# Attention maxima folded into the query operand through a DRAM row instead of through a second turning of the queries

**Profile.** The page is one execution under the profiler, slowest core; times in us unless marked ns, Lnnn a source line. Parts: engine busy times, 40 slices in busy tenths (PEclk is TensorE's granted clock), DMA queues, the critical chain, the costliest instruction groups (busy, mean ns, idle before and its releaser), DMA issues. The chain is left out here.

```text
span 2259.2 us, 29209 instructions
## 1 busy us (share of the span) xinstructions
PE 2053.9 (91%) x10801; PEld 1440.5 (64%) x10801; DVE 1391.6 (62%) x2320; ACT 867.4 (38%) x1804; POOL 942.3 (42%) x498
## 2 busy tenths in 40 slices
PE   3899999879999999979938999998799999999798
PEld 1688988645555555538717889886455555555386
DVE  1777200496788788877508772004967887888774
ACT  1532311533555555442115223115345555554421
POOL 0311210134888788840003113102358887887400
PEclk8999999988999999989969999999899999999899
DMA  7332321100001111023374323211101101110343
GB/s 282 130 108 73 89 77 54 36 24 26 19 18 26 27 20 20 15 104 120 107 272 131 112 73 91 79 46 36 42 11 20 20 21 27 20 20 14 112 119 105
DMA packets 188759, 154.99 MB, mean 69 GB/s; under 512 B 125181, under 2 KB 152257, under 8 KB 186561
## 3 DMA queue, kind: packets, MB, share of 16 engines
q1 hardware_dynamic: 185424, 152.56, 22.3%
q10 hardware_dynamic: 3184, 0.47, 0.1%
HBM read 114.58 MB, written 38.42 MB: 68 GB/s over the span
## 5 line engine op out<-in xcount | busy, mean ns | idle before, releaser
L1188 POOL TENSOR_TENSOR prob_sums<-prob_sums,probs 128x1024 f32<-128x1024 f32 x246 | 586.4, 2384 | 72.2 <-ACT probs L1353 43.8
L1353 ACT ACTIVATE probs<-scores 128x512 f32<-128x512 f32 x672 | 360.8, 604 | 374.5 <-PE scores L1246 158.6
L567 POOL TENSOR_TENSOR w_lo<-w_stage,w_hi 128x512 fp32r<-128x512 f32 (+2 forms) x112 | 132.2, 1211 | 758.9 <-ACT w_hi L477 758.8
L1404 DVE TENSOR_REDUCE neg_max_parts<-work 128x1 f32<-128x512 f32 (+1 forms) x640 | 395.9, 684 | 67.4 <-PE work L1226 62.0
L418 PE MATMUL z_acc<-w_hi,h_hi 128*128 128x512 f32 (+1 forms) x640 | 238.5, 373 | 13.1 <-DVE h_lo L586 10.8
L418 PE MATMUL z_acc<-w_lo,h_hi 128*128 128x512 f32 (+1 forms) x640 | 235.6, 368 | 0.0
L418 PE MATMUL z_acc<-w_hi,h_lo 128*128 128x512 f32 (+1 forms) x640 | 235.4, 368 | 0.0
L675 DVE SCALAR_TENSOR_TENSOR oc<-h_tr,oc 128x512 f32<-128x512 f32 x10 | 6.4, 692 | 331.1 <-ACT oc L525 331.1
L418 PE MATMUL z_acc<-h_hi,w_hi 128*128 128x512 f32 (+1 forms) x480 | 173.3, 361 | 0.0
L418 PE MATMUL z_acc<-h_hi,w_lo 128*128 128x512 f32 (+1 forms) x480 | 172.4, 359 | 0.0
L418 PE MATMUL z_acc<-h_lo,w_hi 128*128 128x512 f32 (+1 forms) x480 | 172.1, 359 | 0.0
(11 more groups left out here) (239 smaller groups left out, 3687.3 us busy)
## 6 DMA issues: line engine op xcount, KB each, us to landing
w_stage<-in_w_in SPq DMA_DIRECT2D x80, 256.0 KB, 3.0
mod_w<-in_w_mod SPq DMA_DIRECT2D x16, 1024.0 KB, 14.6
z_scratch<-z_out SPq DMA_DIRECT2D x60, 256.0 KB, 2.0
cv<-u_scratch SPq DMA_DIRECT2D x20, 512.0 KB, 6.3
mod_w<-in_w_mod SPq DMA_DIRECT2D x16, 512.0 KB, 21.1
u_scratch<-z_out SPq DMA_DIRECT2D x32, 256.0 KB, 2.0
out_y_sample<-y_tiles SPq DMA_DIRECT2D x16, 512.0 KB, 5.1
q_rawA<-z_scratch SPq DMA_DIRECT2D x16, 320.0 KB, 4.2
```

Source lines behind the costliest of these rows:

```text
L567: pool.tensor_tensor(w_lo[:, n % RING, 0:cols], stage[:, n % STAGES, 0:cols], w_hi[:, n % RING, 0:cols].bitcast(F32), ALU.subtract).then_i ...
L1188: ins = pool.tensor_tensor(a, a, pr[:, n % NPB, :], ALU.add)
L1353: act.activation(pr[:, n % NPB, c * NB:(c + 1) * NB], sc[m % SCORE_BANKS][:, :], ACT.Exp, scale=SCALE[u]).then_inc(s["a_exp"], 1)
L1404: dve.tensor_reduce(dst, src, AX_X, ALU.max, negate=True).then_inc(s["a_wkdve"], 1)
```

**Old kernel.**

| what | us |
|---|---|
| median of 3 runs (lowest to highest) | 2261.11 (2258.74 to 2262.06) |
| profiled execution, span | 2259.2 |
| PE busy in it | 2053.9 (91%) |
| DVE busy | 1391.6 (62%) |
| POOL busy | 942.3 (42%) |
| ACT busy | 867.4 (38%) |

**Reference program.**

```python
s = jnp.einsum('bkgqd,bksd->bkgqs', qb, k).astype(jnp.float32) * scale      # A
p = jax.nn.softmax(s, axis=-1).astype(v.dtype)
return jnp.einsum('bkgqs,bksd->bkgqd', p, v)
...
a = jax.nn.softmax(s1, axis=-1) - lam32 * jax.nn.softmax(s2, axis=-1)       # B
return jnp.einsum('bhqs,bhsd->bhqd', a.astype(v.dtype), v)
```

**Patch.** The second turning of the queries and ACT's copies of it are gone (`PREP` 30 becomes 27). DVE writes the negated maxima to a tile of their own, `neg_max`. For each of three groups of tiles (sample tiles 0 to 3, 4 to 7, the prompt) SP stores the columns to DRAM, element by element in token order, waits for the store, and loads them back as one row of the query operand. The first scores of a unit wait for the first row, those of its second half for the second, those from the middle on for the third. The order of the maxima is changed, so that tiles 0 to 3 are finished first. In A the rounded keys are copied to both halves of the partitions in place of the rounded queries being stacked twice, and ACT copies the rounded queries from `qT` to `qT2` in the middle of the unit before; B uses `qT` itself.

```diff
 UNITS = 2 * A_HEADS
-PREP = 30
+PREP = 27
+ROW_TILES = 4
+SECOND_Q_AT = 4, 6, 7
 PREP_Q, PREP_MAX, PREP_LAST = 3, 6, 27
...
             act.copy(ks[:, :, 0:w], k[:, :, :])
-        act.copy(qs[:, :, w:2 * w], q[:, :, :])
     else:
...
     k_lo = ks[:, :, w:2 * w] if u == "A" else ks[:, :, 2 * w:3 * w]
-    q_lo = att["qst2"][:, :, 0:w] if u == "A" else qs[:, :, w:2 * w]
+    q_lo = qs[:, :, w:2 * w]
     if fresh(u, h):
...
-        v, kst, qst, qst2 = att["v"], att["kst"], att["qst"], att["qst2"]
+        v, kst, qst = att["v"], att["kst"], att["qst"]
...
         qT = {u: sb(f"qT{u}", [P, TOK], F32R) for u in (A, B)}
-        qT2 = {u: sb(f"qT2{u}", [P, TOK], F32R) for u in (A, B)}
+        qT2 = sb("qTA2", [P, TOK], F32R)
+        mst = sb("neg_max", [P, 2, T], F32R)
         pr = sb("probs", [P, NPB, DEC_SEQ])
...
         block = ctx.enter_context(nc.Block())
-        m_cols = {A: qst2[:, :, HEAD_DIM], B: qst[B][:, :, 3 * B_QK]}
+        m_row0 = {A: HEAD_DIM, B: 3 * B_QK}
+        m_cols = {u: mst[:, x, :] for x, u in enumerate((A, B))}
+        m_rows = {A: qT2, B: qT[B]}
...
+        max_parts = []
+        for t0 in range(0, TS, ROW_TILES):
+            max_parts += [((t, c), [(t, c * NB, NB)]) for t in range(t0, t0 + ROW_TILES) for c in range(2)]
+            max_parts += [((t, 2), [(t, 2 * NB, SEQ), (t + 1, 2 * NB, SEQ)]) for t in range(t0, t0 + ROW_TILES, 2)]
+        max_parts.append(((TS, 2), [(TS, KT_S * P, SEQ), (TS + 1, KT_S * P, SEQ)]))
+        row_groups = [slice(t0, t0 + ROW_TILES) for t0 in range(0, TS, ROW_TILES)] + [slice(TS, T)]
...
+            def max_row(p):
+                u, h = of_unit(p)
+                for g, tiles in enumerate(row_groups):
+                    if g < 2:
+                        sp.wait_ge(s["a_nm"], 2 * p + g + 1)
+                    else:
+                        wait_read(sp, prep_use(p, PREP - 1))
+                    cols = slice(tiles.start * P, tiles.stop * P)
+                    sp.dma_start(io["Ms"][p % 2:p % 2 + 1, cols].rearrange("a (t p) -> p (a t)", p=P), m_cols[u][:, tiles].bitcast(F32), allow_slow_non_contiguous=True
+                                 ).then_inc(s["a_mstore"], 16)
+                    sp.wait_ge(s["a_mstore"], 16 * (3 * p + g + 1))
+                    sp.dma_start(m_rows[u][m_row0[u]:m_row0[u] + 1, cols].bitcast(F32), io["Ms"][p % 2:p % 2 + 1, cols]
+                                 ).then_inc(s[f"a_mrow{g}"], 16)
...
-            for p in range(UNITS - 2):
+            max_row(0)
+            for p in range(UNITS - 1):
+                if p == UNITS - 2:
+                    max_row(p + 1)
+                    break
...
+                max_row(p + 1)
...
                     pe.wait_ge(s[f"a_split{u}"], h + 1)
-                if i == PREP_LAST:
-                    pe.wait_ge(s["a_nm"], p + 1)
...
                                        start=True, stop=True)
-                elif i < PREP_MAX or i >= PREP_LAST:
-                    g = i - (PREP_Q if i < PREP_MAX else PREP_LAST)
-                    src = qst2 if u == A and i >= PREP_LAST else qst[u]
+                elif i < PREP_MAX:
+                    g = i - PREP_Q
                     for t in range(4 * g, min(4 * g + 4, T)):
-                        mm = pe.matmul(bank[:, (t - 4 * g) * P:(t - 4 * g + 1) * P], src[:, t, :], per["ident_r"][:, :],
+                        mm = pe.matmul(bank[:, (t - 4 * g) * P:(t - 4 * g + 1) * P], qst[u][:, t, :], per["ident_r"][:, :],
                                        start=True, stop=True)
...
                     m, rows = i - PREP_MAX, P if u == A else 3 * B_QK
-                    if m < 2 * TS:
-                        parts = [(m // 2, (m % 2) * NB, NB)]
-                    else:
-                        q0 = 2 * (m - 2 * TS)
-                        keys0 = 2 * NB if q0 < TS else KT_S * P
-                        parts = [(q0, keys0, SEQ), (q0 + 1, keys0, SEQ)]
-                    for x, (t, k0, n) in enumerate(parts):
+                    for x, (t, k0, n) in enumerate(max_parts[m][1]):
                         mm = pe.matmul(bank[:, x * SEQ:x * SEQ + n], qT[u][0:rows, tile_rows(t)], kT[u][0:rows, k0:k0 + n],
...
                     pe.wait_ge(s["a_exp"], m - SCORE_BANKS + 1)
+                if i == 0:
+                    pe.wait_ge(s[f"a_mrow{c}"], 16 * (p + 1))
+                if i == MIDDLE and c == 0:
+                    pe.wait_ge(s["a_mrow2"], 16 * (p + 1))
                 if i == 0 and c == 0:
                     wait_read(pe, prep_use(p, PREP - 1))
+                if u == A and i == 0 and c == 0:
+                    pe.wait_ge(s["a_qhi2"], 3 * (h + 1))
                 bank = sc[m % SCORE_BANKS]
...
                         pe.matmul(out, kT[u][:, keys], qT[u][:, q], start=True, stop=False)
-                        mm = pe.matmul(out, kT2[:, keys], qT2[u][:, q], start=False, stop=True)
+                        mm = pe.matmul(out, kT2[:, keys], qT2[:, q], start=False, stop=True)
                     else:
-                        mm = pe.matmul(out, kT[u][:, keys], qT2[u][:, q], start=True, stop=True)
+                        mm = pe.matmul(out, kT[u][:, keys], qT[u][:, q], start=True, stop=True)
                 mm.then_inc(s["a_scores"], 1)
...
                     weigh(p, i)
-                pieces(nxt, PREP_LAST, PREP - PREP_LAST)
                 if nxt == UNITS:
...
                 bank = wk[prep_use(p, i) % WORK_BANKS]
-                if i < PREP_Q:
-                    cols = slice(i * NB, (i + 1) * NB)
+                cols = slice(i * NB, (i + 1) * NB)
+                if u == A:
+                    act.copy(kT[u][0:HEAD_DIM, cols], bank[0:HEAD_DIM, :])
+                    act.copy(kT[u][HEAD_DIM:P, cols], bank[0:HEAD_DIM, :])
+                    ins = act.copy(kT2[0:HEAD_DIM, cols], bank[HEAD_DIM:P, :])
+                else:
                     ins = act.copy(kT[u][:, cols], bank[:, :])
-                    if u == A:
-                        ins = act.copy(kT2[0:HEAD_DIM, cols], bank[0:HEAD_DIM, :])
-                else:
-                    g = i - PREP_LAST
-                    cols = slice(g * NB, min((g + 1) * NB, TOK))
-                    ins = act.copy(qT2[u][:, cols], bank[:, 0:cols.stop - cols.start])
                 ins.then_inc(s["a_wkact"], 1)
+            def second_q(p, g):
+                cols = slice(g * NB, min((g + 1) * NB, TOK))
+                wait_read(act, prep_use(p, PREP_Q + g))
+                act.copy(qT2[0:HEAD_DIM, cols], qT[A][0:HEAD_DIM, cols]).then_inc(s["a_qhi2"], 1)
...
                                     stand(nxt, x)
-                        if i == LAST:
-                            for x in range(PREP_LAST, PREP):
-                                stand(nxt, x)
+                        if i in SECOND_Q_AT and of_unit(nxt)[0] == A:
+                            second_q(nxt, SECOND_Q_AT.index(i))
                     if p == NORM_AT[1] and i == MIDDLE:
...
-            for i in range(PREP):
-                if i < PREP_Q or i >= PREP_LAST:
-                    stand(0, i)
+            for i in range(PREP_Q):
+                stand(0, i)
+            for g in range(PREP_MAX - PREP_Q):
+                second_q(0, g)
             for p in range(UNITS):
...
                     dve.wait_ge(s["a_work"], worked(p, i))
-                    if m < 2 * TS:
-                        dst, src = nmx[:, m // 2, m % 2:m % 2 + 1], bank[:, :]
+                    (t, part), pieces = max_parts[m]
+                    if part < 2:
+                        dst, src = nmx[:, t, part:part + 1], bank[:, :]
                     else:
-                        q0 = 2 * (m - 2 * TS)
-                        dst = nmx[:, q0:q0 + 2, 2] if q0 < TS else m_cols[u][:, TS:T]
+                        dst = nmx[:, t:t + 2, 2] if t < TS else m_cols[u][:, TS:T]
                         src = bank[:, :].rearrange("p (t n) -> p t n", t=2)
                     dve.tensor_reduce(dst, src, AX_X, ALU.max, negate=True).then_inc(s["a_wkdve"], 1)
-                wait_read(dve, prep_use(p, PREP_LAST - 1))
-                dve.tensor_reduce(m_cols[u][:, 0:TS], nmx[:, 0:TS, :], AX_X, ALU.min).then_inc(s["a_nm"], 1)
+                    if t == TS or part < 2 or (t + 2) % ROW_TILES:
+                        continue
+                    wait_read(dve, prep_use(p, i))
+                    tiles = row_groups[t // ROW_TILES]
+                    dve.tensor_reduce(m_cols[u][:, tiles], nmx[:, tiles, :], AX_X, ALU.min).then_inc(s["a_nm"], 1)
...
-            dve.memset(kT2[HEAD_DIM:, :].bitcast(F32), 0.0).then_inc(s["a_out"], 1)
-            dve.wait_ge(s["a_out"], 1)
-            dve.memset(kT2[HEAD_DIM:HEAD_DIM + 2, :].bitcast(F32), 1.0)
+            dve.memset(qT2[HEAD_DIM:, :].bitcast(F32), 0.0).then_inc(s["a_zero"], 1)
+            dve.memset(qT[B][3 * B_QK:, :].bitcast(F32), 0.0).then_inc(s["a_zero"], 1)
+            dve.wait_ge(s["a_zero"], 2)
+            dve.sem_inc(s["a_out"], 1)
```

(16 more changed lines are left out.)

**Outcome.** Run time went up by 15.0%.

The changed kernel takes 2600.16 us (median of 4 runs, 2595.88 to 2600.97) against 2261.59 us before: ratio 1.1496, 95% interval 1.1482 to 1.151, some 339 us slower. From the page of the changed kernel: instructions and busy times, the clock that PE was granted in 40 slices, and the two lines of first scores, which now wait for a DMA.

The account below looks back on a forecast made before the run. PE, busy for 91% of the span, was taken to bound attention. Turning removed -22 us, late second scores +8, uncovered heads of both layers +5: -9 us in sum, forecast 2252 us, range 2238 to 2290.

Parts of the forecast that it names:

- This term of its sum: Store of 512 single elements of the maxima to DRAM, estimated at 2.8 us within the 5.3 us store-and-load path.
- The round trip: Store 2.8 us, load 2.0, semaphores and issue 0.5: 5.3 us from last maxima to second row, half a microsecond late in A.
- The slower case that the prediction allowed for: Slow single-element stores: 7.5 us instead of 5.3, second scores 2.2 us later, about 2300 us; slower by over 0.2% had 0.28.
- The gain: Second turning removed at unit ends: 16 A ends at 1.27 us, 14 B ends at 0.15, about 22 us saved.
- ACT's changes: Changes to ACT's work, claimed with DVE's to be off the path; no term in the sum.
- The direction: Whole kernel forecast faster, by -9 us; faster by over 0.2% had chance 0.58, within 0.2% 0.14.
- The 8 us that the prediction had: At A ends the second row comes half a microsecond late for second scores: 16 x 0.5 = 8 us lost.

**Why the prediction was wrong.**

**The main cause.** The changed kernel took 2600.2 us against 2261.6 before, because the store of the negated maxima, 512 single 4-byte elements laid side by side in DRAM, lands only after 8.8 us. The prediction had put it at 2.8 us, from small transfers that land in 1.9 to 2.7, all with pieces of 128 bytes or more. This term of its sum failed. With the same 512 elements written 64 bytes apart the store landed in 1.8 us and the kernel took 2248.7 us; with the bytes packed in pieces of 16 it landed in 1.4 us and the kernel took 2249.7 us. So 350 us hang on where the elements lie. In the slow store the packets are through 1.3 us after the issue, and the other 7.3 us pass with the DMA engines empty; in the packed one 0.4 us pass after the last packet. What happens in that time no trace shows, only that the store's time falls from 8.8 over 3.9, 2.5 and 1.7 us as the distance of the elements goes from 4 over 8 and 16 to 32 bytes.

The Trainium skill, page "DMA: Bandwidth & Descriptors", section "Specifications", says that transfers below 512 B make the DMA engine read, modify and write. All pieces compared here are below that, and stores of the same 512 pieces of 4 bytes took 1.8 us 64 bytes apart and 8.8 us side by side, so by these runs the price hangs on the neighbours and not on the size alone. The Trainium skill, same page, section "Anatomy of one DMA — SWDGE (gpsimd) path", puts the fixed cost of a DMA issued from GpSimd at about 2.0 us, nearly constant, and most of it down to the receipt of the target memory. The stores here are issued by SP, and what they spend after the last packet is not constant: 7.3 of 8.6 us in the slow one, 0.4 of 1.4 in the packed one. The measurement decides.

**The round trip.** The prediction had 5.3 us between the last maxima and the second scores, and so half a microsecond of waiting at the end of an A unit and none at the end of a B unit. It was 13.3 us and 14.1 us, and PE waited 7.6 us and 7.5 us. Beside the store two smaller terms were missed. SP takes its waits in order, so the second store is issued 1.6 us (end of A) or 2.3 us (end of B) late, behind the first; issuing it at once brought the kernel to 2503.8 us. And the load took 3.2 us with the next store of neighbouring elements issued 0.3 us behind it, while with well-spaced stores a load was through in 1.3 us (issued at 523.99, scores at 525.32); that the store behind it is the reason was not tested.

**The clock.** The prediction counted waits only. After the wait at the end of an A unit PE worked 8 us at a granted clock of 0.50, the 1.2 GHz level; after the one at the end of a B unit it was 0.50 for the first 5 us. With 30 matmuls whose results are thrown away put into each wait, the clock stayed at 1.00 and the kernel took 2502.2 us instead of 2600.2. For one pair of units, an A and a B, the 21.29 us between the kernel before and the changed one divide so: -1.40 for the turning, +14.75 for the chain that nothing covers (70.73 with the clock held, less 55.98 without the DMAs), +7.94 for the clock (78.67 less 70.73). These are differences from one kernel to the next, so they add up by construction. With the matmuls in the wait the chain was also shorter by 1.7 us a pair, so 6.2 to 7.9 us are the clock's. Over the whole kernel the chain costs 256 us (2502.2 less 2246.1) and the clock at most 98. The slower case that the prediction allowed for, a round trip of 7.5 us and about 2300 us, was too low for the same reason, and because its round trip was itself 6 us short.

**The gain.** The prediction had the second turning removed at 1.27 us for an A end and 0.15 for a B end, 22 us in all. For the pair measured this was right: without the DMAs it is 1.40 us shorter, all of it in the A unit, 22.4 us over 16. In the second half of a layer it is 1.2 us, and there the B unit gains 0.6 us of it (26.1 instead of 26.7), more than the 0.15 of the prediction.

**Off the path.** The prediction put ACT's changes at nothing. In the one B unit a layer in which fresh A keys are prepared in the middle of attention, ACT makes three copies of each piece of keys instead of two, and PE waits for the exponentials behind them: 32.76 us instead of 28.30, again with a dip of the clock (to 0.54) behind a wait of 2.2 us. The cause is read from the timeline; no run takes the third copy out. So without the DMAs the whole kernel gained 16.6 us and not 22.

**The direction** was wrong with the store. With a store of ordinary length (elements 64 bytes apart) the kernel is faster than before: 2248.7 us measured, 2252 forecast. That the two numbers are so near is partly luck. The 8 us that the prediction had for second scores half a microsecond late did not come (the pair took 55.96 us, and 55.98 without the DMAs), and in their place the unit with fresh A keys took 4.6 and 4.8 us more in the two layers, which the prediction did not have.

**What to carry to other kernels.**

Before a column is turned into a row through DRAM, see to where its elements land: pieces of 16 bytes, or single elements 16 bytes or more apart, landed in 1.4 to 2.5 us, the same elements side by side in 8.8. Take a DMA's time from one with the same layout of pieces, not from one of the same size. And price a new wait of PE that recurs each unit with the slow clock behind it: here the waits cost 256 us and the clock behind them up to another 98, some 0.4 us for each microsecond.

**What the runs showed of the hardware that was not expected.**

- A store of 512 elements of 4 bytes to consecutive DRAM addresses lands in 8.8 us, one of 256 in 8.3: halving the elements saves 0.5 us, doubling their distance 4.9.
- After the last packet of such a store another 7.3 us pass until SP is released; with pieces of 16 bytes it is 0.4 us.
- Two such stores issued some 7 us apart, so that they overlap for about 1 us, took 8.1 us each (median), no more than one behind the other (8.8).
- PE's granted clock fell to 0.50 after 7.6 us of idling and stayed there for 8 us of work, and after another wait of 7.5 us for some 5; it was also low, 0.61 and then 0.54 in two stretches of 4 us, around and behind a wait of only 2.2 us.
